# Routing 256 tokens to 16 experts from unscaled tokens, with two more expert slabs resident

## The chip, the cores and the metric

The kernel runs on one NeuronCore of one Trainium2 chip. The metric is device time in microseconds (us) of one execution. Before the change it is 2014.5 us, the median of 3 runs (2012.81 to 2023.87).

## The reference

Two transformer blocks run one after the other on 256 tokens of width 1024, all in fp32. The first (diffusion-style block with a Hyena branch, differential attention and two feed-forward halves) and the mixing half of the second (RWKV-7, banded attention) are the same in both kernels. The change lies in the last stage of the second block, an expert-choice mixture of experts. Cut to what matters:

```python
def expert_choice_moe(h, w_router, w_gate, w_up, w_down):     # h = rms_norm(x, norm_ffn_g)
    cap = CAPACITY_FACTOR * T // N_EXPERTS                    # 2 * 256 // 16 = 32 tokens for each of 16 experts
    affinity = softmax(h @ w_router)                          # 256 x 16, over the experts
    top_vals, top_idx = top_k(swapaxes(affinity, 1, 2), cap)  # for each expert its 32 best tokens
    xs = h[top_idx]
    hid = silu(xs @ w_gate) * (xs @ w_up)                     # 1024 -> 1024 for each expert
    ys = (hid @ w_down) * top_vals
    return zeros_like(h).at[top_idx].add(ys)
x = x + merged @ w_out                                        # "wout" below
x = x + expert_choice_moe(...); return rms_norm(x, norm_final_g)
```

`rms_norm(x, g)` is `x * rsqrt(mean(x*x) + eps) * g`: one factor per token, one per feature.

## The kernel before

Activations are held transposed, feature on the partition and token on the free axis: `x[:, k, token]` with k = 0 to 7. Every engine runs a program written out by hand; semaphores order them. Weights come from memory in slabs of 128 x 2048 fp32 (1 MiB). SyncE (SP) issues all slab loads, in order, and each waits until what held its place in on-chip memory (the "arena", 23 pages of one slab) is used up.

The experts have 192 slabs: 16 experts x 3 matrices x 4. TensorE (PE) uses them in 48 steps of 4 slabs (`group_product`): 4 experts at once, 32 rows each. 24 slabs have places of their own: 16 in `ex_flat` (`EX_RING`), 3 "late" ones of two halves (`ex_late`, `EX_LATE` = 3), 5 in `ex_next`, which reuse pages of slabs 0 to 4. The other 168 come as 42 transfers of 4 slabs into a ring of 4 places (`ex_step`). The first 19 can be loaded before any expert product; from `ex_next` on, each load waits on `ex_started`, which PE raises by GROUP = 4 at the first matmul of each step. The first ones wait for 2 * GROUP, that is, for the second step to begin.

Ahead of the experts, in the order of time:

- `wout` (L935, PE): 16 tiles of 128 features x 128 tokens, first the 8 of tokens 0 to 127, then the 8 of tokens 128 to 255. VectorE (DVE) adds each tile to x (`add_out`, L2958), ScalarE (ACT) squares it (L1830), GpSimd (POOL) sums the squares (L861).
- For each half PE sums the squares over partitions (`stat_of_sum`, L955), ACT takes the root (L1834), DVE the reciprocal (L2249) and writes the normalised tokens h (`normalise`, L2291, 8 instructions).
- PE transposes h for the token copies `htok` (`tokens_out`, L1667), multiplies h by the router (`route`, L1659); DVE takes the maximum over experts (L2973), ACT the exponentials and their sum (L2203), DVE divides (L2977, L2980); PE transposes the affinities to 16 x 256 (L1683).
- DVE finds each expert's 32nd largest value by four rounds of MAX8 and three of MATCH_REPLACE (L2991, L2994), marks what is above or equal to it, numbers the marks by two running sums (L3002, L3008) and writes slot numbers (L3010).
- PE transposes the slots (L1689), DVE makes one-hot matrices OH (L3018), PE gathers the tokens of the first 4 experts with them (`gather`, L1700), and the first expert step begins (L1739).

## Time and profile before

| | before |
|---|---|
| median of 3 runs | 2014.5 us |
| profiled execution, its own time | 2018.64 us |
| span of its trace, first to last instruction | 2016.8 us |
| PE busy | 1793.5 us (89%) |
| DVE busy | 812.7 us (40%) |
| read from memory | 423.56 MB, mean 211 GB/s |
| mean granted TensorE clock | 0.935 of full |

Times in the rows are counted from the span's start. The span is 1.8 us shorter than its execution's own time, which is 4.1 us above the median. A granted clock of 1.00 is 2.4 GHz and 0.50 is 1.2 GHz. An fp32 matmul appears as two MATMUL records, a transpose as one.

### The profile page before, as it was taken

The page shows a single profiled execution, that of the slowest core. Times are in us where ns is not written, and L with a number is a line of the kernel's source. Part 1 is how long each engine was busy: PE and PEld are TensorE (multiplying, and loading weights), DVE is VectorE, ACT ScalarE, POOL GpSimd, SP SyncE. Part 2 cuts the span into 40 slices and gives each one's busy share as a digit, 9 for nine tenths or more (in the row PEclk, how much of TensorE's full clock was granted, in tenths as well). Part 3 has the DMA queues.
Part 4 walks back from the last instruction along what each step waited for, and adds up shares of the span by engine and source line. Part 5 has one row for each costly group of instructions (what it writes and reads, how often), then busy time and mean ns, then how long its engine had stood idle before and what let it go on. Part 6 is the DMA issues. An engine that isn't in the chain of part 4 may idle for free.

```text
span 2016.8 us, 29059 instructions
## 1 busy us (share of the span) xinstructions
PE 1793.5 (89%) x12002; PEld 1378.5 (68%) x12002; DVE 812.7 (40%) x1643; ACT 307.2 (15%) x704; POOL 103.2 (5%) x116
## 2 busy tenths in 40 slices
PE   7999999999999999999999999999997775566655
PEld 2788888888884887769999998888777221121212
DVE  4766667964431131734674247532534010000001
ACT  2200000011210011412111124212322000000000
POOL 2000000010100000001000003511001000000000
PEclk9999999999999999999999999989998877787877
DMA  8343335955441113126545853000367899999996
GB/s 358 139 139 125 130 130 192 350 188 188 150 142 63 63 64 125 63 84 209 201 170 188 292 188 113 19 22 24 146 273 291 348 431 432 431 431 432 431 431 256
DMA packets 46320, 426.10 MB, mean 211 GB/s; under 512 B 5283, under 2 KB 5764, under 8 KB 14988
## 3 DMA queue, kind: packets, MB, share of 16 engines
q1 hardware_dynamic: 36576, 387.04, 49.3%
q10 hardware_dynamic: 9644, 37.59, 5.2%
q8 instruction: 79, 1.29, 0.3%
q14 instruction: 21, 0.17, 0.0%
HBM read 423.56 MB, written 1.05 MB: 211 GB/s over the span
## 4 chain that ended last, share of the span: by engine, by line
PE 30%; DMA 19%; DVE 3%; POOL 2%; issue 1%; ACT 1%; SPq 0%; POOLq 0%; DVEq 0%; ACTq 0%
DMA arena<-experts_ring_dram 19%; PE bank L935 14%; PE bank L1110 6%; PE bank L1489 3%; PE bank L1739 2%; PE bank L1321 1%; DVE arena L2843 0%; PE bank L1592 0%; PE bank L1640 0%; POOL rstd L861 0%; PE bank L1371 0%; PE bank L1700 0%; DVE rstd L2249 0%; POOL arena L916 0%; PE bank L1566 0%
## 5 line engine op out<-in xcount | busy, mean ns | idle before, releaser
L935 PE MATMUL bank<-arena 128*128 128x256 f32 (+2 forms) x3552 | 684.0, 354 | 6.7 <-DVE arena L2694 2.0
L935 PEld LDWEIGHTS bank<-arena 128*128 128x128 f32 x3552 | 582.9, 192 | 98.4 <-issue 33.2
L1739 PE MATMUL bank<-arena 128*32 128x512 f32 x1536 | 247.3, 804 | 157.2 <-DMA arena<-experts_ring_dram 153.9
L1739 PEld LDWEIGHTS bank<-arena 128*32 128x32 f32 x1536 | 66.2, 142 | 332.8 <-issue 330.2
L1059 PE MATMUL bank<-arena 128*128 128x256 f32 x880 | 193.9, 379 | 0.0
L1059 PEld LDWEIGHTS bank<-arena 128*128 128x128 f32 x880 | 167.3, 190 | 23.0 <-issue 0.5
L1110 PE MATMUL bank<-arena 128*128 128x128 f32 x1064 | 119.0, 275 | 0.0
L1110 PEld LDWEIGHTS bank<-arena 128*128 128x128 f32 x1064 | 118.9, 192 | 0.0
L3037 DVE TENSOR_TENSOR arena<-arena,bank 128x512 f32<-128x512 f32 x8 | 5.5, 687 | 247.9 <-PE bank L1739 247.9
L861 POOL TENSOR_TENSOR rstd<-sq 128x128 f32<-128x128 f32 (+2 forms) x9 | 6.7, 741 | 1252.7 <-ACT sq L1830 1252.7
L2413 DVE SCALAR_TENSOR_TENSOR arena<-arena 128x1024 f32<-128x1024 f32 x56 | 68.4, 1221 | 0.0
L1489 PE MATMUL bank<-arena 64*64 64x64 f32 x2048 | 62.6, 221 | 0.9 <-POOL arena L916 0.7
L1489 PEld LDWEIGHTS bank<-arena 64*64 64x64 f32 x2048 | 61.7, 137 | 1.8 <-POOL arena L916 1.4
L3043 DVE COPY arena<-bank 128x512 f32<-128x512 f32 x4 | 2.8, 692 | 146.1 <-PE bank L1739 146.1
L1202 PE MATMUL bank<-arena 128*128 128x256 f32 x256 | 55.6, 379 | 0.0
L1202 PEld LDWEIGHTS bank<-arena 128*128 128x128 f32 x256 | 48.6, 190 | 7.0 <-issue 0.5
L1830 ACT ACTIVATE sq<-bank 128x128 f32<-128x128 f32 (+1 forms) x48 | 14.9, 311 | 251.8 <-PE bank L935 249.5
L2412 DVE SCALAR_TENSOR_TENSOR fh<-arena 128x1024 f32<-128x1024 f32 x36 | 44.1, 1224 | 11.4 <-DMA arena<-ada_rest_dram 8.9
L1321 PE MATMUL bank<-arena 128*128 128x128 f32 x384 | 47.2, 279 | 1.1 <-DVE arena L2281 1.0
L1321 PEld LDWEIGHTS bank<-arena 128*128 128x128 f32 x384 | 44.6, 192 | 3.1 <-DVE arena L2281 2.9
L1888 ACT ACTIVATE arena<-bank 128x256 f32<-128x256 f32 x22 | 8.3, 382 | 227.0 <-PE bank L1059 227.0
L1830 ACT ACTIVATE sq<-arena 128x128 f32<-128x128 f32 (+2 forms) x80 | 29.1, 371 | 85.8 <-DVE arena L2958 47.0
(400 smaller groups left out, 1854.5 us busy)
## 6 DMA issues: line engine op xcount, KB each, us to landing
arena<-dense_dram SPq DMA_DIRECT2D x167, 1024.0 KB, 4.9
arena<-experts_ring_dram SPq DMA_DIRECT2D x41, 4096.0 KB, 26.9
arena<-ada_rest_dram ACTq DMA_DIRECT2D x56, 512.0 KB, 4.9
arena<-experts_dram SPq DMA_DIRECT2D x21, 1024.0 KB, 9.0
arena<-ada_head_dram SPq DMA_DIRECT2D x8, 1024.0 KB, 23.5
arena<-experts_ring_dram SPq DMA_DIRECT2D x2, 2048.0 KB, 25.4
arena<-experts_dram SPq DMA_DIRECT2D x6, 512.0 KB, 11.6
arena<-tokens_dram ACTq DMA_DIRECT2D x1, 2048.0 KB, 20.4
```

What stands on the lines that cost most here:

```text
L861: ins = nc.gpsimd.tensor_tensor(acc, square_slot(r, 0, n) if j == 1 else acc, square_slot(r, j, n), add)
L935: ins = mm(out, lhsT=w, rhs=rhs(k), start=k == 0, stop=k == k_tiles - 1)
L1059: ins = mm(ps[b][:, o:o + T], lhsT=lhs(k), rhs=rhs(k), start=k == 0, stop=k == 3)
L1110: ins = mm(ps[b][:, o:o + P], lhsT=lhs(k), rhs=rhs(k), start=k == 0, stop=k == 3)
L1202: ins = mm(ps[tt][:, 0:256], lhsT=h1[:, k, tt * P:tt * P + P], rhs=ring_wide[slot][:, k, :], start=k == 0, stop=k == KD - 1)
L1321: ins = mm(ps[b][:, o:o + P], lhsT=w, rhs=h[:, k, half * P:half * P + P], start=k == 0, stop=k == KD - 1)
L1489: ins = mm(out[r64, H * hd:H * hd + H], lhsT=lhs[r64, 8 * d + hd, :], rhs=eye2[r64, :] if rhs is None else rhs[r64, 8 * d + hd, :], start= ...
L1739: ins = mm(ps[banks[half]][32 * e:32 * e + 32, :], lhsT=lhs[:, 2 * kp + par, CAP * e:CAP * e + CAP], rhs=slab[e][par][:, half * 512:half * ...
L1830: A(square_slot(r, j, n), src, ACT.Square).then_inc(ready, 1)
L1888: A(in_up[s][:, 0, :], ps[a][:, 0:T], ACT.Copy).then_inc(in_copied, 1)
L2412: stt(scratch[:, :], w, 1.0, cond_wide[:, 0:D], mult, mult, accum_out=ada_acc[:, 2 * t:2 * t + 1])
L2413: stt(w, w, 1.0, cond_wide[:, D:2 * D], mult, mult, accum_out=ada_acc[:, 2 * t + 1:2 * t + 2]).then_inc(ada_used, 1)
```

## The change

The router and the token copies no longer read normalised tokens. The norm's weight is multiplied into the router matrix once (POOL, `router_scaled`) and into a diagonal `gdiag` with which PE makes the token copies; the per-token factor is a column of 128 values (`token_scale`) that is applied as a scale in the exponential, in the maximum and in the copy to `htok`. `normalise` of both halves goes. The sums of squares come out as columns of 128 tokens (`stat_column`). The first half's route moves into `wout`. The top-k reads the affinities in place, the ties are numbered by one running sum over "above" followed by "equal", 512 wide, and PE adds the two parts while transposing. The last two feature blocks of the first gather come after the fourth expert step. Five slabs are "late" (two halves lie in the small buffers `sil` and `sq`), three in `ex_next`, so 21 can be resident ahead of the first expert product instead of 19; the ring places rotate.

```diff
-EX_LATE = 3
+EX_LATE = 5
...
-           ("route", {0: 1, 1: 1, 2: 1}), ("htok", {5: 2, 6: 2}), ("gather0", {5: 1, 6: 1}),
+           ("route", {7: 1, 0: 1, 1: 1, 2: 1}), ("htok", {5: 2, 6: 2}), ("gather0", {5: 1, 6: 1}),
...
-        ex_next = [page(i, SLAB) for i in (11, 12, 13, 14, 19)]
-        ex_step = [page(i, GROUP * SLAB) for i in (15, 0, 19, 11)]
+        ex_next = [page(i, SLAB) for i in (11, 12, 13)]
+        ex_step = [page(i, GROUP * SLAB) for i in (19, 15, 0, 11)]
         ex_flat = [page(i, SLAB) for i in EX_PAGES]
-
-        ex_late = [[page(5, D), page(5.5, D)], [page(4.5, D), page(8.5, D)], [page(6, D), page(6.5, D)]]
...
+        ex_late = [[page(5, D), page(5.5, D)], [page(6, D), page(6.5, D)], [page(4.5, D), sil[:, :]],
+                   [page(8, D), page(8.5, D)], [page(10.5, D), sq[:, :]]]
...
-        OHW_g = page(10.5, 256, P)
-        OHT = page(10.625, 256)
+        gdiag = page(10, 1024, P)
+        ones2 = page(4, 2 * T)[0:N_EXP]
+        OHW_g = rstd[:, 0:T].rearrange("p (t n) -> p t n", n=P)
+        OHT = rstd[:, T:2 * T]
...
+        over, slot = fh[0:N_EXP, 0:2 * T], fh[0:N_EXP, 2 * T:4 * T]
...
-            got(sp, "wout", 3, 3)
-            expert(12, 13, 14, 15)
             expert_late(1)
-            for half in range(2):
-                got(sp, "htok", 5 + half, 1)
+            sp.wait_ge(mix_ready, 2)
             expert_late(2)
-
-            for n in range(5):
-                sp.wait_ge(ex_started, 3 * GROUP if n == 4 else 2 * GROUP)
+            for m in range(N_DENSE - RING, N_DENSE):
+                if m < N_DENSE - 1:
+                    sp.wait_ge(slab_started, m + 2)
+                else:
+                    got(sp, "wout", 3, 3)
+                expert(EX_RING - RING + m % RING)
+            expert_late(3)
+            sp.wait_ge(full[4], norm_fill(14) + 1)
+            expert_late(4)
+
+            for n in range(3):
+                sp.wait_ge(ex_started, 2 * GROUP)
                 sp.dma_start(ex_next[n], dram["experts"][EX_RING + EX_LATE + n]).then_inc(ex_next_in[n], 16)
 
...
-            for j, used in enumerate((4, 5, 7, 7)):
+            for j, used in enumerate((3, 4, 5, 7)):
                 step(j, dram["experts_ring"][j], GROUP * used)
...
-            sum_squares(13, P)
-            sum_squares(14, P)
+            pool.wait_ge(router_in, 16)
+            nc.gpsimd.tensor_tensor(router_v, router_v, c("nffn", 0, 8).unsqueeze(2).to_broadcast([P, KD, N_EXP]), mult)\
+                .then_inc(router_scaled, 1)
+            got(pool, "batt", 7, 0)
+            nc.gpsimd.tensor_tensor(gdiag, ident.unsqueeze(1).to_broadcast([P, KD, P]),
+                                    c("nffn", 0, 8).unsqueeze(2).to_broadcast([P, KD, P]), mult).then_inc(gdiag_ready, 1)
+            sum_squares(13, P, KD - 1)
+            sum_squares(14, P, KD - 1)
...
+            def stat_column(r):
+
+                ready, used, at = sums(r)
+                pe.wait_ge(used, 7 * at + 7)
+                pe.wait_ge(evac[4], norm_fill(r))
+                mm(ps[4][:, 0:1], lhsT=sum_slot(r, P), rhs=ones[:, 0:1], start=True, stop=False)
+                pe.wait_ge(ready, KD * at + KD)
+                mm(ps[4][:, 0:1], lhsT=square_slot(r, KD - 1, P), rhs=ones[:, 0:1], start=False, stop=True)\
+                    .then_inc(full[4], 1)
...
+            def route(tt, lo=0, hi=KD):
+                b = (7, 0)[tt]
+                if lo == 0:
+                    take(pe, "route", b, 0)
+                for k in range(lo, hi):
+                    evacuated(pe, "wout", k % 4, 2 * tt + k // 4)
+                    ins = mm(ps[b][:, 0:N_EXP], lhsT=x[:, k, tt * P:tt * P + P],
                              rhs=router_v[:, k, :], start=k == 0, stop=k == KD - 1)
-                return ins
+                if hi == KD:
+                    ins.then_inc(full[b], 1)
+
+            def affinities_out(tt):
+                pe.wait_ge(aexp, tt + 1)
+                if tt == 0:
+                    take(pe, "route", 1, 0)
+                ins = nc.tensor.transpose(ps[1][0:N_EXP, tt * P:tt * P + P], tiny[:, 32 + 16 * tt:48 + 16 * tt], ident)
+                if tt:
+                    ins.then_inc(full[1], 1)
...
                 for q_ in range(4):
-                    ins = nc.tensor.transpose(ps[5 + half][:, q_ * P:q_ * P + P],
-                                              h[:, half * 4 + q_, tt * P:tt * P + P], ident)
+                    f = half * 4 + q_
+                    ins = mm(ps[5 + half][:, q_ * P:q_ * P + P], lhsT=x[:, f, tt * P:tt * P + P], rhs=gdiag[:, f, :],
+                             start=True, stop=True)
...
-            pe.wait_ge(h_ready, 8 * KD)
+            def wout_norms(t):
+                if t == KD:
+                    stat_column(13)
+                elif t == KD + 2:
+                    pe.wait_ge(router_scaled, 1)
+                    route(0)
+
+            by_halves("wout", KD, mix2, wout_norms)
+            affinities_out(0)
+            route(1, 0, KD - 1)
+            stat_column(14)
+            route(1, KD - 1, KD)
+            pe.wait_ge(gdiag_ready, 1)
             tokens_out(0)
-            stat_of_sum(14, P)
             tokens_out(1)
-            pe.wait_ge(router_in, 16)
-            take(pe, "route", 0, 0)
-            route(0)
-            route(1).then_inc(full[0], 1)
+            affinities_out(1)
             tokens_out(2)
-            pe.wait_ge(aexp, 2)
-            take(pe, "route", 1, 0)
-            for t2 in range(2):
-                ins = nc.tensor.transpose(ps[1][0:N_EXP, t2 * P:t2 * P + P], tiny[:, 32 + 16 * t2:48 + 16 * t2], ident)
-            ins.then_inc(full[1], 1)
             tokens_out(3)
             pe.wait_ge(slot_ready, 1)
             take(pe, "route", 2, 0)
             for tt in range(2):
-                ins = nc.tensor.transpose(ps[2][:, tt * N_EXP:tt * N_EXP + N_EXP], fh[0:N_EXP, tt * P:tt * P + P],
-                                          ident[0:N_EXP, 0:N_EXP])
+                for part in range(2):
+                    o = part * T + tt * P
+                    ins = mm(ps[2][:, tt * N_EXP:tt * N_EXP + N_EXP], lhsT=slot[:, o:o + P],
+                             rhs=ident[0:N_EXP, 0:N_EXP], start=part == 0, stop=part == 1)
             ins.then_inc(full[2], 1)
...
+            def gather(stage, k, i, lo=0, hi=KD):
...
-            gather("gather0", 0, 0)
+            gather("gather0", 0, 0, 0, 6)
...
+                        if first:
+                            gather("gather0", 0, 0, 6, KD)
...
-            group(0)
+            group(0, first=True)
...
+            def affinity(tt):
...
+                b = (7, 0)[tt]
+                A(tiny[:, 32 + 16 * tt:48 + 16 * tt], ps[b][:, 0:N_EXP], ACT.Exp, bias=tiny[:, 16 + tt:17 + tt],
+                  scale=tiny[:, 24 + tt:25 + tt], accum_out=tiny[:, 20 + tt:21 + tt]).then_inc(evac[b], 1)
...
             for half in range(2):
                 for j in range(KD):
                     evacuated(act, "wout", j % 4, 2 * half + j // 4)
                     square(13 + half, j, x[:, j, half * P:half * P + P], P)
-                root(13 + half, P)
-
-            act.wait_ge(nm_ready, 2 * HEADS + 1)
-            for tt in range(2):
-                ins = A(tiny[:, 32 + 16 * tt:48 + 16 * tt], ps[0][:, 16 * tt:16 * tt + 16], ACT.Exp,
-                        bias=tiny[:, 16 + tt:17 + tt], accum_out=tiny[:, 20 + tt:21 + tt])
-            ins.then_inc(evac[0], 1)
+                    if half and j == 4:
+                        affinity(0)
+                    elif half and j == 5:
+                        A(tiny[:, 1:2], eps[:, 0:1], ACT.Sqrt)
+                act.wait_ge(full[4], norm_fill(13 + half) + 1)
+                A(sd[:, half:half + 1], ps[4][:, 0:1], ACT.Sqrt, bias=eps[:, 0:1], scale=1.0 / D).then_inc(evac[4], 1)
+            affinity(1)
             for n in range(4):
                 tt, half = n // 2, n % 2
                 got(act, "htok", 5 + half, tt)
-                A(htok[:, tt, half * 512:half * 512 + 512], ps[5 + half][:, :], ACT.Copy).then_inc(evac[5 + half], 1)
+                A(htok[:, tt, half * 512:half * 512 + 512], ps[5 + half][:, :], ACT.Copy, scale=tiny[:, 24 + tt:25 + tt])\
+                    .then_inc(evac[5 + half], 1)
             got(act, "gather0", 5, 0)
```

PE, from the last tiles of wout to the first expert steps, of the kernel before (`L1667` makes token copies, `L1659` is the router, `L1683` the affinities, `L1689` the slots, `L1700` the gather, `L1739` the experts):

```order
L935 MATMUL bank<-arena 128x128 x72
L955 MATMUL bank<-rstd,small 128x128
L935 MATMUL bank<-arena 128x128 x56
L1667 MATMUL bank<-small,arena 128x128 x4
L955 MATMUL bank<-rstd,small 128x128
L1667 MATMUL bank<-small,arena 128x128 x4
L1659 MATMUL bank<-router,arena 128x16 x16
L1667 MATMUL bank<-small,arena 128x128 x4
L1683 MATMUL bank<-small,tiny 16x128 x2
```

And of the changed kernel (`L950` is wout, `L1669` and `L1671` the column of sums, `L1680` the router, `L1689` the affinities, `L1698` the token copies):

```order
L950 MATMUL bank<-arena 128x128 x72
L1669 MATMUL bank<-small,rstd 128x1
L1671 MATMUL bank<-small,sq 128x1
L950 MATMUL bank<-arena 128x128 x16
L1680 MATMUL bank<-router,arena 128x16 x8
L950 MATMUL bank<-arena 128x128 x40
L1689 MATMUL bank<-small,tiny 16x128
L1680 MATMUL bank<-router,arena 128x16 x7
L1669 MATMUL bank<-small,rstd 128x1
L1671 MATMUL bank<-small,sq 128x1
L1680 MATMUL bank<-router,arena 128x16
L1698 MATMUL bank<-arena 128x128 x8
```

The router product of the first half now stands between the tiles of wout, that of the second half in front of the token copies, and the second transposition of affinities (a further L1689) follows the last row.

SP, from the last dense slab to the first ring transfer, before (`L779` and `L783` are the resident and the late slabs, `L819` ex_next, `L823` the ring):

```order
L788 DMA arena<-dense_dram 128x2048 [waits slab_started] x3
L779 DMA arena<-experts_dram 128x2048 [waits full3]
L779 DMA arena<-experts_dram 128x2048 x3
L783 DMA arena<-experts_dram 128x1024 x2
L783 DMA arena<-experts_dram 128x1024 [waits full6,full5]
L783 DMA arena<-experts_dram 128x1024
L819 DMA arena<-experts_dram 128x2048 [waits ex_started] x5
```

And now (`L782` and `L786` are the resident and the late slabs, `L828` ex_next):

```order
L791 DMA arena<-dense_dram 128x2048 [waits slab_started] x3
L786 DMA arena<-experts_dram 128x1024 x2
L786 DMA arena<-experts_dram 128x1024 [waits mix_ready]
L786 DMA sil<-experts_dram 128x1024
L782 DMA arena<-experts_dram 128x2048 [waits slab_started] x3
L782 DMA arena<-experts_dram 128x2048 [waits full3]
L786 DMA arena<-experts_dram 128x1024 x2
L786 DMA arena<-experts_dram 128x1024 [waits full4]
L786 DMA sq<-experts_dram 128x1024
L828 DMA arena<-experts_dram 128x2048 [waits ex_started] x3
```

Two late slabs and three of the four resident ones moved ahead of the end of wout (`full3`), and three loads instead of five are left behind the wait on `ex_started`.

## Rows read from the trace of the kernel before

**Rows 1.** The page's chain that ended last, by engine and line.

```profile
PE 30%; DMA 19%; DVE 3%; POOL 2%; issue 1%; ACT 1%; SPq 0%; POOLq 0%; DVEq 0%; ACTq 0%
```

**Rows 2.** The chain in order of time: start, us, what.

```profile
1997.05 1.92 PE bank L1739 x16
```

**Rows 3.** Timeline of SP's queue: start, us from first to last issue, operation.

```profile
1541.32 2.01 SPq L779 DMA_DIRECT2D arena<-experts_dram  x4
...
1571.46 3.76 SPq L819 DMA_DIRECT2D arena<-experts_dram  x5
```

**Rows 4.** Stretches: us, busy of PE, PEld, DVE, ACT, POOL, PEclk, DMA share, GB/s.

```profile
1530.00:1541.00 11.00, 11.00 (x101) 11.00 (x100) 4.69 (x15) 1.83 (x6) 2.72 (x6) 1.00 0.35 142
...
1560.00:1567.00 7.00, 6.73 (x36) 6.61 (x39) 1.15 (x4) 1.88 (x2) 0.00 (x0) 0.54 0.00 0
...
1700.00:1900.00 200.00, 125.32 (x780) 44.08 (x776) 13.48 (x22) 7.25 (x11) 0.00 (x0) 0.79 1.00 431
```

**Rows 5.** Timeline of the routing, from wout's last add to the top-k.

```profile
1541.12 0.60 PE L1667 MATMUL bank<-small,arena 128*128 128x128 f32 x4
...
1543.07 0.37 ACT L1834 ACTIVATE sd<-bank,eps 128x128 f32<-128x128 f32 x1 [1.11 <-PE bank L955]
...
1543.30 4.61 PE L1659 MATMUL bank<-router,arena 128*128 128x16 f32 x32
1543.45 1.28 ACT L2203 ACT_TABLE_LOAD   x1
...
1544.55 2.19 DVE L2291 SCALAR_TENSOR_TENSOR arena<-arena,col_sb,rstd 128x128 f32<-128x128 f32 x8
...
1548.38 0.27 ACT L2203 ACTIVATE tiny<-bank,tiny 128x16 f32<-128x16 f32 x1 [3.65 <-DVE tiny L2975]
1548.55 0.19 ACT L2203 ACTIVATION_READ_ACCUMULATOR tiny<-bank,tiny 128x1 f32 x1
...
1551.12 0.41 DVE L2986 COPY fh<-bank 16x256 f32<-16x256 f32 x1 [1.51 <-PE bank L1683]
```

**Rows 6.** Groups of 1541 to 1572 us by form: busy us, mean ns | idle before.

```profile
L3008 DVE TENSOR_TENSOR_SCAN sq<-fh,sq 16x256 f32<-16x256 f32 x1 | 0.7, 678 | 0.0
...
L1683 PE MATMUL bank<-small,tiny 128*16 128x128 f32 x2 | 0.6, 421 | 0.0
...
L3018 DVE TENSOR_TENSOR arena<-small,sil 128x128 f32<-128x128 f32 x2 | 0.5, 290 | 0.0
...
L3010 DVE TENSOR_TENSOR fh<-sq 16x256 f32<-16x256 f32 x1 | 0.4, 411 | 0.0
...
L2999 DVE TENSOR_SCALAR sq<-fh,sil 16x256 f32<-16x256 f32 x1 | 0.3, 339 | 0.0
```

**Rows 7.** Timeline of PE from the slots to the first expert steps, and a later gather.

```profile
1559.06 0.39 PE L1689 MATMUL bank<-small,fh 16*128 16x16 f32 x2 [7.13 <-DVE fh L3010]
...
1560.27 6.75 PE L1700 MATMUL bank<-arena 128*128 128x128 f32 x32 [0.81 <-DVE arena L3018]
...
1566.95 17.37 PE L1739 MATMUL bank<-arena 128*32 128x512 f32 x160
...
1652.38 3.84 PE L1700 MATMUL bank<-arena 128*128 128x128 f32 x32
```

**Rows 8.** Half-microsecond stretches about falls and rises of the granted clock (columns as in Rows 4).

```profile
1545.50:1546.00 0.50, 0.50 (x6) 0.50 (x5) 0.50 (x3) 0.00 (x0) 0.00 (x0) 0.93 0.96 393
...
1566.00:1566.50 0.50, 0.50 (x4) 0.50 (x4) 0.00 (x0) 0.00 (x0) 0.00 (x0) 0.59 0.00 0
...
1590.00:1590.50 0.50, 0.50 (x8) 0.22 (x4) 0.00 (x0) 0.00 (x0) 0.00 (x0) 0.70 2.12 918
```

**Rows 9.** Timeline of PE: the product that began at the low clock.

```profile
1587.56 4.98 PE L1739 MATMUL bank<-arena 128*32 128x512 f32 x32 [3.23 <-DMA arena<-experts_dram]
```

**Rows 10.** Timeline of ScalarE at an earlier change of table.

```profile
1483.30 1.28 ACT L2192 ACT_TABLE_LOAD   x1
1484.60 0.63 ACT L2192 ACTIVATE arena<-fh 128x512 f32<-128x512 f32 x1
```

**Rows 11.** Timeline of GpSimd, last masks of the scan stage.

```profile
1373.91 2.50 POOL L916 TENSOR_TENSOR arena<-arena 128x512 f32<-128x512 f32 x2 [3.13 <-PE bank L1489]
```

More of the change, by code:

```diff
@@ L1745, in group_product, with group @@
                             ins.then_inc(full[banks[half]], 1)
-            def group(i, last=False):
+            def group(i, last=False, first=False):
                 take(pe, "moe", 2, i * 2)
@@ L2971, in _ @@
[L2971 to L2980 removed]
+            aff = tiny[:, 32:64].rearrange("p (t e) -> p t e", e=N_EXP)
@@ new lines, in token_scale, with logit_maximum @@
+            def token_scale(tt):
+                dve.wait_ge(evac[4], norm_fill(13 + tt) + 1)
+                do(V.reciprocal(tiny[:, 24 + tt:25 + tt], sd[:, tt:tt + 1]))
+            def logit_maximum(tt):
+                b = (7, 0)[tt]
+                got(dve, "route", b, 0)
+                do(V.tensor_reduce(tiny[:, 16 + tt:17 + tt], ps[b][:, 0:N_EXP], AXX, mx_op))
+                settle()
+                ts_(tiny[:, 16 + tt:17 + tt], tiny[:, 16 + tt:17 + tt], tiny[:, 24 + tt:25 + tt], -1.0, mult, mult)\
+                    .then_inc(nm_ready, 1)
@@ new lines, in affinity @@
+            def affinity(tt):
+                evacuated(dve, "route", (7, 0)[tt], 0)
+                do(V.reciprocal(tiny[:, 20 + tt:21 + tt], tiny[:, 20 + tt:21 + tt]))
+                settle()
+                ts_(aff[:, tt, :], aff[:, tt, :], tiny[:, 20 + tt:21 + tt], None, mult).then_inc(aexp, 1)
+            do(V.memset(ones2, 1.0))
+            for n in range(2 * KD):
+                add_out(n)
+                if n == KD + 1:
+                    token_scale(0)
+                elif n == KD + 3:
+                    logit_maximum(0)
+                elif n == KD + 5:
+                    affinity(0)
@@ L2981, in _ @@
+            token_scale(1)
+            logit_maximum(1)
+            affinity(1)
             E16 = slice(0, N_EXP)
-            affT, work, slot = fh[E16, 2 * T:3 * T], fh[E16, 3 * T:4 * T], fh[E16, 0:T]
-            gt, eq, run, sel = (sq[E16, i * T:i * T + T] for i in range(4))
-            top, n_gt, room = rt[E16, 480:488], rt[E16, 488:489], rt[E16, 489:490]
+            affT, work, top = ps[1][E16, 0:T], fh[E16, 3 * T:4 * T], tiny[E16, 8:16]
             got(dve, "route", 1, 0)
-            do(V.tensor_copy(affT, ps[1][E16, 0:T]))
@@ L2987, in _ @@
-            V.tensor_copy(work, ps[1][E16, 0:T]).then_inc(evac[1], 1)
+            for i in range(CAP // 8):
+                do(V.max(top, work if i else affT))
+                settle()
+                if i + 1 < CAP // 8:
+                    do(V.match_replace(work, top, work if i else affT, -1.0))
+                    settle()
+            do(ts_(over[:, 0:T], affT, top[:, 7:8], None, ALU.is_gt))
+            ts_(over[:, T:2 * T], affT, top[:, 7:8], None, ALU.is_equal).then_inc(evac[1], 1)
@@ L2988, in _ @@
             evacuated(dve, "route", 1, 0)
             settle()
-            for i in range(CAP // 8):
-                do(V.max(top, work))
-                settle()
-                if i + 1 < CAP // 8:
-                    do(V.match_replace(work, top, work, -1.0))
-                    settle()
-            do(V.memset(ones2, 1.0))
-            do(ts_(gt, affT, top[:, 7:8], 0.0, ALU.is_gt, add, accum_out=n_gt))
-            do(ts_(eq, affT, top[:, 7:8], None, ALU.is_equal))
-            settle()
```

93 lines of the change are left out of this document (30 added, 63 removed).

## The prediction, made before the changed kernel was run

> **What bounds the kernel now.** First the chain that ended last: by engine it is PE for 30% and DMA for 19%, so two bounds follow one another [rows 1]. Then the stretches: from 1700 to 1900 us the DMA engines are busy for 1.00 of the time at 431 GB/s while PE is busy for 125 of 200 us; the experts are bound by their weights [rows 4]. From 1560 to 1567 us the DMA share is 0.00: memory is idle, since every place is full and SP waits for PE's first expert steps [rows 4]. SP's queue shows the gate open at 1571.46, when `ex_next` is issued [rows 3]. The last of the weights has landed and PE's last step starts at 1997.05 [rows 2]. So the time is: the gate (1571.46) + 173 slabs of stream (5 and 168; 425.6 us) + a tail of 19.7 us to the span's end of 2016.8, which the change leaves alone. A slab is 1.0486 MB, at 431 GB/s 2.43 us. Only two things can move the end: when the gate opens, and how many slabs are still to come then. Faster or slower steps behind it hide in the stream.
>
> **Slabs.** 171 instead of 173 are left behind the gate: -2 x 2.43 = -4.9 us. Condition: the 21 slabs ahead of it have landed in time. DMA is busy only 0.35 of 1530 to 1541 us [rows 4], and the SP rows of the order put two late slabs and three resident ones there. At wout's end three remain, 7.3 us of transfer, the last released some 2.4 us later; they are in by about 1552, 14 us ahead of the gate. No dense load is queued behind them. Behind the gate three slabs last 7.3 us, and the ring's first transfer is released one product later (about 4 us), so the stream has no hole unless the clock is low there, when the next product is some 7 us off and the hole is under 1 us.
>
> **The gate, term by term.** wout's end, W, is 1541.1 before, where PE's first token copy stands [rows 5].
>
> (a) W itself. The first half's route puts 16 MATMULs into wout's second half. They load 128-column weights; at the high clock 32 such records take 3.84 us [rows 7], 0.12 each: 1.9 us. The column of sums has four records where there were two: +0.2. W moves by +2.1, to 1543.2, since PE has no gap there (11.00 busy of 11.00, [rows 4]). Between 0 and twice the term bound it.
>
> (b) From W to the top-k. Before it is 1551.12 - 1541.12 = 10.0 [rows 5], with root, a table load, the reciprocal, 2.19 us of normalising, router, exponentials, a token copy ahead of the transposition. Now: one transposition and 14 router records (1.8), four records of the column (0.5), the root of one column (0.25, from 0.37 for 128 columns), the table load for the exponential 1.28 [rows 5], which stood beside the normalising and now is on the path, the exponential 0.27 and its accumulator 0.19, two small vector operations of about 0.2, and one transposition with its landing 0.35. That is 1.8 + 0.5 + 0.25 + 1.3 + 0.45 + 0.45 + 0.35 = 5.1. Reciprocal and maximum (three small ones) lie beside the table load. The two token copies ahead of the transposition are 16 records, 1.9 us, from W + 2.5 to W + 4.4, against affinities at W + 4.75: covered by 0.35 us at the high clock; at the low one (6.75 us for 32 records, 0.21 each, [rows 7]) it costs +1.1. Term: -4.9.
>
> (c) Top-k to slots. Before 1551.12 to 1559.06, 7.9 us [rows 5, 7]. MAX8 and MATCH_REPLACE stay at 3.3. Gone are two copies (0.41 each), a memset, one sum, three steps on 256. Now two comparisons from the bank (0.34 in on-chip memory; 0.4 each as the bank copy has it), a running sum over 512 (0.68 for 256; less 0.14 fixed, twice the rest: 1.2), a product over 512 (0.41 for 256: 0.7) [rows 6], and 0.1 of waits: 3.3 + 0.8 + 1.2 + 0.7 + 0.1 = 6.1. Term: -1.8. If the comparison from the bank cost as much as a running sum, +0.5; if the scan had no fixed part, +0.15.
>
> (d) Slots to gather. Before 1559.06 to 1560.27 [rows 7], 1.2 us, two transpositions (0.39), a copy and two one-hot products (0.29 each, [rows 6]). Now 8 records with weight loads at the low clock of up to 0.2, 1.35 with landing, and the products read the bank: 0.6, no copy. 1.9, term +0.7; at the high clock +0.1.
>
> (e) Gather to the gate. Before 11.2 us: 6.7 of gather, 4.5 for the first product until the second has begun and SP issues [rows 7, 3]. Now 24 of 32 records come first. The clock decides: it was low until 1566.4, 6.2 us after PE began the gather at 1560.27 [rows 7, 8]. In the other case near it, the product that began at 1587.56 at 0.50, it rose within 1590.0 to 1590.5, 2.7 us on [rows 8, 9]. Taking the middle, 4.5: 21 records at 0.21, 3 at 0.12, 4.8 + 4.5 = 9.3, term -1.9. With a rise at 6.2 the term is -1.1, with the high clock throughout 2.9 + 4.5 = 7.4, -3.8; with the low one to the gate 5.1 + 9.0 = 14.1, +2.9.
>
> Hidden: the last quarter of the gather and a wait of about 1 us for its copy stand before the fifth step; SP needs that step's start only when 7 slabs are already queued. The weighted one-hots are made for each group while DVE waits for products. GpSimd's `gdiag` of 128 x 1024 is 4 products of 128 x 512, which take 1.25 us each [rows 11]: 2.5 us for 1024 columns, early in the attention stage, beside PE's own work; 0, or up to +2.5 if it holds DVE there.
>
> Sum: gate 2.1 - 4.9 - 1.8 + 0.7 - 1.9 = -5.8, slabs -4.9: -10.7 us. Against the profiled execution, 2018.64 - 10.7 = 2007.9, and its span 2016.8 - 10.7 = 2006.1; the median of the runs is 4.1 us below the profiled one, so 2014.5 - 10.7 = 2003.8 us.
>
> **A rule weighed.** Term (b) puts one change of table on the path, and row and page differ on its price. At 1483.30 a load takes 1.28 us and the next activation starts at 1484.60 [rows 10], so the whole change costs 1.30. The Trainium skill, "ScalarE: Activation LUTs", section "What ACT_TABLE_LOAD costs", adds a drain of about 1380 ns to the load, 2.66 us for every change of set; an estimate from that page puts the same term 1.4 us higher. The row shows no such drain, and I go by the row.
>
> **Rivals.**
> - *The clock stays high through the gather.* PE now has less idle time before it. For it: PE's idle stretch ahead of the slots shrinks from 7.1 us [rows 7] to about 5. Against: the clock fell before at 1545.95, while PE was still busy with router products [rows 8]. Then (e) is -3.8 and (d) +0.1: 2.5 us less, 2001.3.
> - *The table change costs more than its row.* One such mechanism is a drain between root and load, which here would lie wholly ahead of the exponential. The row against it is above; its size, as bounded by one more load time (1.28), gives 2005.1.
> - *The two slabs gain nothing,* because they land late or the stream has a hole as long as they are: for it, they are issued last of all; against, 14 us of room. 2003.8 + 4.9 = 2008.7. The same time comes out if the shorter routing is lost to waits and only the slabs pay.
> - *The 16-column router products pull the clock down inside wout* (the other side). For it: the clock fell in the midst of such products [rows 8]. Price: the 5 tiles left are 80 records at 0.21 in place of 0.12, +7.2; route, column and token copies +2.9 (18 records, and (b)'s 1.1 for the copies); a low clock up to the gate +4.8 against (e). Together +14.9: 2018.7, slower than before. It decides from 10.7 us, which means low from the 11th tile on to the gate. Against: only 1.9 us of such products stand there, with full 128-column work before and behind; before, they had gone on for 2.7 us since 1543.30 [rows 5] and came after gaps of PE.
>
> **How the numbers follow.** Forecast 2003.8, 70%; its own range, from the clock's rise (-1.9 to +0.8 in (e)) and the 0.5 to 1 us left open in (a) to (d), is 2001 to 2007. Clock high 12%, table 4%, slabs or routing without gain 9%, clock falls in wout 5%. The range to hold the time 8 in 10: 2000.0 to 2009.5, with the runs' own scatter in it. A difference of 0.5% is 10 us, which is about what a measurement of this kernel can tell from no change; the bound, 2004.4, runs close by the forecast. A little over half of its 70% lies below it, 40, and the high clock's 12, with 2 of the table's: faster 0.54. The rest of these with slabs and half of the last rival is the same, 0.42; slower by as much 0.04.
>
> **What would show it.** SP's first issue of `ex_next` near 1565.7 (three loads, where five stood at 1571.46), and the last products 168 + 3 slabs later, near 1986.4. wout's end near 1543.2, the first MAX8 5.1 us later, slots at 6.1 after that. In the stretches DMA idle for longer ahead of the gate, and full at 431 GB/s behind it. The forecast is wrong if the gate is not 4 to 8 us earlier, if the clock falls before wout's end, or if DMA shows holes between the gate and the first ring transfer.

## The result, and the profile after

The changed kernel takes 2009.24 us (median of 20 runs, 2000.34 to 2017.35), the kernel before in the same comparison 2017.51; the ratio is 0.9962, 95% interval 0.9950 to 0.9974, or 7.7 us less. Forecast was 2003.8, 10.7 less. Three more comparisons of the same pair, below, gave 0.9947, 0.9963 and 0.9972; the mean of the four is 0.9961, 7.9 us less. So the sign is right, the predicted size is about a third too large, and the gain stays under 0.5% (10 us), the bound that the forecast ran close by. The time lies just inside the range that was to hold it (2000.0 to 2009.5) and outside the forecast's own 2001 to 2007; against the median of 2014.5 that the forecast stood on it is only 5.3 us less.

The profiled run of the changed kernel took 2004.48 us, its span is 2002.4. That is 14.4 below the span before, but 3.9 of it come before the stretch that the change shortens: the first `wout` tile with 128-column weights starts 3.9 us earlier. In the four profiles taken of the kernel before, this start lies between 1506.13 and 1514.29, in the six of the changed kernel between 1504.56 and 1511.91: it differs by 7 to 8 us from execution to execution of one and the same kernel. So all readings below are taken from that tile, called S. First the timeline of TensorE (start, us, operation) in the changed kernel, with the routing on the other engines; line numbers are those of the changed kernel (L1689 affinities and scale, L1725 slots, L1736 gather, L1776 expert products):

```profile
1508.32 16.34 PE L950 MATMUL bank<-arena 128*128 128x128 f32 x144 [0.97 <-DVE arena L2739]
...
1539.24 0.27 PE L1689 MATMUL bank<-small,tiny 128*16 128x128 f32 x1
...
1541.46 0.26 ACT L2248 ACTIVATE sd<-bank,eps 128x1 f32<-128x1 f32 x1 [1.38 <-PE bank L1671]
...
1541.73 1.28 ACT L2236 ACT_TABLE_LOAD   x1
...
1543.03 0.36 ACT L2236 ACTIVATE tiny<-bank,tiny 128x16 f32<-128x16 f32 x1
...
1544.32 0.42 DVE L3040 MAX8 tiny<-bank 16x8 f32<-16x256 f32 x1 [0.37 <-PE bank L1689]
...
1547.66 0.47 DVE L3045 TENSOR_SCALAR fh<-bank,tiny 16x256 f32<-16x256 f32 x1
...
1548.56 1.21 DVE L3049 TENSOR_TENSOR_SCAN fh<-arena,fh 16x512 f32<-16x512 f32 x1
1549.81 0.68 DVE L3051 TENSOR_TENSOR fh<-fh 16x512 f32<-16x512 f32 x1
...
1550.54 1.34 PE L1725 MATMUL bank<-small,fh 16*128 16x16 f32 x8 [4.37 <-DVE fh L3051]
...
1552.45 5.49 PE L1736 MATMUL bank<-arena 128*128 128x128 f32 x24 [0.58 <-DVE arena L3057]
...
1557.87 13.97 PE L1776 MATMUL bank<-arena 128*32 128x512 f32 x128
```

Against [rows 5] and [rows 7]: root, table load, exponential and accumulator now stand in a row, and the 2.19 us of normalising are gone; MAX8 starts 5.1 us behind `wout`'s end (1539.24), the slots 6.2 later, the gather 1.9 later. SP's queue (start, us from first to last issue), the answer to [rows 3], with the gate open:

```profile
1562.42 1.28 SPq L828 DMA_DIRECT2D arena<-experts_dram  x3
```

The chain that ended last, in order of time, the answer to [rows 2]: last step and first scatter.

```profile
1982.94 1.92 PE bank L1776 x16
...
1985.72 3.69 PE bank L1826 x16
```

From S to the gate are 54.10 us, where the kernel before had 59.25; from the gate to the last step 420.52 (425.59); from there to the end 19.46 (19.75). The stretches (columns as in [rows 4]) show the gate's wait in its new place, and the stream unchanged behind it:

```profile
1541.00:1552.00 11.00, 6.04 (x47) 5.52 (x46) 6.78 (x20) 4.53 (x8) 0.00 (x0) 0.96 0.96 388
1552.00:1560.00 8.00, 7.54 (x44) 5.86 (x48) 1.33 (x4) 1.88 (x2) 0.00 (x0) 0.63 0.02 7
1560.00:1567.00 7.00, 7.00 (x72) 1.97 (x68) 0.00 (x0) 0.00 (x0) 0.00 (x0) 1.00 0.49 186
...
1700.00:1900.00 200.00, 123.49 (x788) 43.78 (x780) 13.88 (x24) 7.26 (x11) 0.00 (x0) 0.82 1.00 432
```

DMA is busy at a share of 0.96 to 1552 (the resident slabs have landed by about then, as predicted), nearly idle, at 0.02, from 1552 to 1560, and runs at 432 GB/s in the stream, 431 before.

### The profile page after: what moved, and what is told of

It is laid out like the page before. It is cut to its first block, busy times and chain, and to the rows that moved or that the text cites. A ratio compares the mean times of both kernels' runs of the same rounds, so it can differ in the third digit from the quotient of the medians.

```text
span 2002.4 us, 29098 instructions
## 1 busy us (share of the span) xinstructions
PE 1778.4 (89%) x12028; PEld 1375.0 (69%) x12028; DVE 805.8 (40%) x1624; ACT 310.4 (16%) x707; POOL 104.6 (5%) x116
## 4 chain that ended last, share of the span: by engine, by line
PE 30%; DMA 19%; DVE 3%; POOL 1%; issue 1%; ACT 1%; SPq 0%; DVEq 0%; POOLq 0%; ACTq 0%
DMA arena<-experts_ring_dram 19%; PE bank L950 14%; PE bank L1125 6%; PE bank L1504 3%; PE bank L1776 2%; PE bank L1336 1%; DVE arena L2888 0%; PE bank L1607 0%; PE bank L1655 0%; PE bank L1386 0%; POOL rstd L870 0%; PE bank L1488 0%; DVE rstd L2294 0%; PE bank L1736 0%; PE bank L1581 0%
## 5 line engine op out<-in xcount | busy, mean ns | idle before, releaser
L950 PE MATMUL bank<-arena 128*128 128x256 f32 (+2 forms) x3552 | 681.5, 353 | 6.7 <-DVE arena L2739 2.0
L950 PEld LDWEIGHTS bank<-arena 128*128 128x128 f32 x3552 | 580.6, 191 | 97.9 <-issue 33.3
L1776 PE MATMUL bank<-arena 128*32 128x512 f32 x1528 | 235.5, 771 | 162.8 <-DMA arena<-experts_ring_dram 161.9
L1776 PEld LDWEIGHTS bank<-arena 128*32 128x32 f32 x1528 | 64.2, 136 | 326.5 <-issue 322.9
## 6 DMA issues: line engine op xcount, KB each, us to landing
arena<-tokens_dram ACTq DMA_DIRECT2D x1, 2048.0 KB, 21.1
```

The lines of the kernel that those rows point to most:

```text
L950: ins = mm(out, lhsT=w, rhs=rhs(k), start=k == 0, stop=k == k_tiles - 1)
L1776: ins = mm(ps[banks[half]][32 * e:32 * e + 32, :], lhsT=lhs[:, 2 * kp + par, CAP * e:CAP * e + CAP], rhs=slab[e][par][:, half * 512:half * ...
```

## The experiments

Each of these kernels has one profile; all but four were also timed, together with the kernel before on the same chip. "Tail" is the time from the last step's start to the span's end. S, gate and last step are read from the same three rows each time.

**c1_changed.** The changed kernel again.

> The changed kernel itself, beside the kernel before on the same chip. Theory A (the gate opens 5.2 us earlier and 171 slabs are left instead of 173, both read from one pair of traces): 10.2 us less than before, ratio 0.995. Theory B (the saving of the one trace is not typical, since the clock's rise after the gather falls elsewhere in most runs): 7 to 8 us less, ratio 0.996 to 0.9965. In its trace, from wout's last tile to the first load behind the gate: A 23.2 us as in the first trace, B more than 25.

2007.59 against 2016.67, ratio 0.9947 (0.9930 to 0.9964). S to gate 54.93, stream 420.50, tail 19.5. From `wout`'s end to the gate are 24.0 us, between theory A's 23.2 and theory B's 25.

**c2_slabs19.** The new routing, but the 19 resident slabs and five `ex_next` loads of before:

```diff
-EX_LATE = 5
+EX_LATE = 3
...
-        ex_next = [page(i, SLAB) for i in (11, 12, 13)]
-        ex_step = [page(i, GROUP * SLAB) for i in (19, 15, 0, 11)]
+        ex_next = [page(i, SLAB) for i in (11, 12, 13, 14, 19)]
+        ex_step = [page(i, GROUP * SLAB) for i in (15, 0, 19, 11)]
...
```

> Only the new routing; 19 slabs resident and 173 behind the gate, as before the change. If the two slabs pay their transfer time: 4.9 us slower than the changed kernel, so about 5.2 us faster than before. The rival (the two slabs gain nothing, since something else delays the stream): the same time as the changed kernel.

2012.79, ratio 0.9973 (0.9954 to 0.9992), 5.2 us above c1_changed. SP's queue and the chain's last step:

```profile
1564.71 3.76 SPq L825 DMA_DIRECT2D arena<-experts_dram  x5
```

```profile
1990.20 3.53 PE bank L1773 x16
```

S (1510.57) to gate is 54.14, as with 21 slabs, and from the gate to the last step 425.49, as before the change. The two slabs are worth 5.0 us, all of it in the stream. Its tail is 21.1: the last product took 3.53 us where 1.92 stood in [rows 2]. (The intervals of the two ratios overlap; the 5.0 is the traces' figure.)

**c3_warm.** Nine matmuls of 256 columns into an unused bank, while VectorE does the top-k:

```diff
             tokens_out(3)
+            pe.wait_ge(evac[4], norm_fill(14) + 1)
+            for _ in range(9):
+                mm(ps[4][:, 0:T], lhsT=ident, rhs=x[:, 0, :], start=True, stop=True)
             pe.wait_ge(slot_ready, 1)
```

> Nine matmuls of 256 columns, whose results nobody reads, stand in PE's idle time between the last token copy and the slots (4.4 us in the trace, 9 x 0.43 = 3.9 us of work). If the low clock at the gather is what costs, the clock stays at 1.00 until the first product, the gather takes 2.9 us instead of 5.5 and slots to one-hot 0.6 less: gate 3 us earlier, 3 us faster than the changed kernel. The rival (the clock there is hidden, the gate is set by something else): the same time, or slower by what the nine matmuls overrun.

2005.15, ratio 0.9945 (0.9927 to 0.9964). The median is 2.4 below c1_changed, but the ratios are alike (0.9947 there), so timing alone does not show the gain; the traces do. Timeline of TensorE, and SP's gate:

```profile
1552.31 4.05 PE L1722 MATMUL bank<-arena,small 128*128 128x256 f32 x18
...
1556.84 1.06 PE L1728 MATMUL bank<-small,fh 16*128 16x16 f32 x8 [0.48 <-DVE fh L3054]
...
1558.48 2.94 PE L1739 MATMUL bank<-arena 128*128 128x128 f32 x24 [0.58 <-DVE arena L3060]
```

```profile
1565.86 1.28 SPq L828 DMA_DIRECT2D arena<-experts_dram  x3
```

The same 24 gather records take 2.94 instead of 5.49 us, and from the gather to the gate are 7.38 us: the 7.4 that the prediction gave for the high clock. The granted clock was 1.00 from `wout`'s end to the gate. S to gate is 51.24, 3.0 below the changed kernel. So the low clock was all that stood between term (e) and its best bound. Slots to gather, term (d), are 1.64 at this clock, 0.3 more than the prediction's +0.1 makes of it (1.3). The tail was 22.3 in this profile, its first scatter 6.02 us.

**c4_gather8.** The first gather in one piece of 32 records, as before:

```diff
-            gather("gather0", 0, 0, 0, 6)
+            gather("gather0", 0, 0)
...
-                        if first:
-                            gather("gather0", 0, 0, 6, KD)
```

> The first gather whole again ahead of the first product (32 records instead of 24). If the split pays what term (e) counted at the clock of the trace (8 records, 0.21 each at the low clock, 0.12 at the high one): gate 1.0 to 1.7 us later than in the changed kernel, and the time as much longer. If the clock's rise sets the gate rather than the count of records (it comes so long after PE begins): under 0.6 us later.

2009.80, ratio 0.9962 (0.9945 to 0.9978), 2.2 above c1_changed, intervals overlapping. Timeline of TensorE:

```profile
1557.96 6.48 PE L1736 MATMUL bank<-arena 128*128 128x128 f32 x32 [0.58 <-DVE arena L3055]
```

The changed kernel's 24 records took 5.49 us, 0.23 each; the 8 more here took 0.99, 0.12 each: the last records of the long gather already ran at the high clock. From the slots to the gate are 12.82 us, against 11.88 to 12.72 in the six profiles of the changed kernel (mean 12.05). The split is worth between 0.1 and 0.9 us, by one profile of this run, not the 1.7 of 8 records at 0.21; of the two expectations, 1.0 to 1.7 and under 0.6, neither is borne out alone.

**d1_tail and d2_warm_tail.** Matmuls into the same bank between the last step's down-projections, alone and with the nine of c3_warm:

```diff
+                    if last:
+                        if kp == 1:
+                            pe.wait_ge(evac[4], norm_fill(14) + 1)
+                        if kp:
+                            keep_warm(7 if kp < 3 else 5)
```

(`keep_warm(n)` issues n matmuls of the identity by 256 columns, 19 in all.)

> The changed kernel with 19 matmuls of 256 columns into an unused bank, put between the down-projections of the last step, so that TensorE does not idle there. Main theory (part of what the spans differ by is the clock of the tail): the time from the last step's start to the span's end, which was 19.5 us in two profiled runs of the changed kernel and 21.1 and 22.3 in three others where the last product or a scatter ran at the low clock, is 19.5 or less in every run; the median falls by 1 to 2 us against the changed kernel, ratio to before about 0.994. Rival (the tail's clock is set by what came before, not by the idle): tail between 19.5 and 22.3 as before, no change of the median. Second rival: the added matmuls stand in the way of the down-projection, tail over 20.5 and the median 1 us or more later. The gate and the stream stay as they are: gate 54 to 55 us behind the first wout tile, last step 420.5 us behind the gate.

> The same matmuls in the last step, and 9 matmuls of 256 columns ahead of the slots' transposition as in the run that showed the gate at 51.2. Main theory: the two gains add: gate 51 to 52 us behind the first wout tile, stream 420.5, tail 19.5 or less; 13 to 15 us below the kernel before, ratio about 0.993. Rival (a clock kept high at one place is taken back at another, as the scatter of 6.02 us in the run with the 9 matmuls alone suggests): gate 51 to 52, but the tail over 21 again or a fall in the first products, and the time within 1 us of the changed kernel's.

d1_tail 2007.54, ratio 0.9958 (0.9942 to 0.9973), 1.7 below the changed kernel beside it (d4); d2_warm_tail 2004.96, 0.9951 (0.9934 to 0.9968), 4.3 below, with intervals that overlap d4's. That is 11.6 below the kernel before and not the expected 13 to 15. Tails 19.5 in both; S to gate 54.11 and 51.25.

**d3_route_out.** The first half's router products out of `wout` and behind it:

```diff
-                elif t == KD + 2:
-                    pe.wait_ge(router_scaled, 1)
-                    route(0)
...
-            affinities_out(0)
+            pe.wait_ge(router_scaled, 1)
+            route(0)
             route(1, 0, KD - 1)
...
```

With it move the first exponential, now behind the same table load as the second, and the first transposition of affinities, now behind two token copies.

> The changed kernel with the first half's 16 router matmuls taken out of wout and put behind it, with both exponentials after the same table load. Main theory (a product moved between two places of TensorE's own path costs the same in both): wout ends 1.9 us earlier, and wout's end to the first MAX8 is 1.9 us longer plus 0.2 to 0.5 for a second exponential and its accumulator, 7.2 to 7.5 us in place of 5.1; the gate 54.3 to 55.5 us behind the first wout tile, the time within 1 us of the changed kernel. Rival (the 16-column products cost more beside wout than behind it, or pull the clock down there): gate 53 or earlier. Other rival (with them in front the clock falls sooner, before the slots): gate 56 or later.

2009.62, 0.9969 (0.9957 to 0.9981), the changed kernel beside it 0.9963. Timeline, TensorE and then VectorE:

```profile
1538.04 3.78 PE L1680 MATMUL bank<-router,arena 128*128 128x16 f32 x30
...
1547.16 0.42 DVE L3034 MAX8 tiny<-bank 16x8 f32<-16x256 f32 x1 [1.64 <-PE bank L1689]
...
1553.38 1.06 PE L1724 MATMUL bank<-small,fh 16*128 16x16 f32 x8 [4.10 <-DVE fh L3045]
```

The total is as expected (S 1508.90 to gate 1563.81, 54.91), its parts are not: `wout`'s end to MAX8 took 9.1 us instead of 7.2 to 7.5, since the clock was 0.50 from 1541 to 1547, under the sums and token copies behind the products, and slots to gate took 10.4 instead of 11.9: the slots ran at the high clock, and of the gather only the part up to 1558 at the low one (24 records in 4.36). In this one profile "a product costs the same in both places" held in the sum only because two effects of the clock cancelled.

**d4_changed_again.** The measure for the three above.

> The changed kernel once more, on the chip of the three above, as their measure and to tell how far two measurements of the same pair differ. Main theory: the stretch from the first wout tile to the gate is 54 to 55 us, the stream 420.5, and what lies ahead of wout and behind the last step differs from run to run by the granted clock; ratio to before 0.995 to 0.996, so 8 to 11 us less. Rival (the change costs something ahead of wout, which two profiled runs did not show): the first wout tile 2 us or more later than in the kernel before, ratio 0.997.

2009.26, 0.9963 (0.9948 to 0.9977). S to gate 54.14, stream 420.64, but a tail of 22.4. S is at 1511.63, within what the kernel before has, so the rival of a cost ahead of `wout` is not borne out.

**e1_before_again and e2_before_tail.** The kernel before, and the kernel before with the matmuls of d1_tail.

> The kernel before itself, so that its stretches are known from a second profile: the predicted saving of 10.7 us stands against 7.7, 10.7 and 7.4 measured. Main theory (the stretches gain what they show, and a tail whose clock varies takes part of it back at random): first wout tile to the gate 59 to 60 us, stream 425.6, tail anywhere from 19.5 to 22.5; ratio to itself 0.998 to 1.002. Rival (the kernel before has a faster tail always, since its last step starts in another phase of the granted clock, and the change lost 1 to 3 us there): tail 19.8 or less again. Second rival: the stretch to the gate varies in the kernel before, and its one profiled run was a long one: gate below 58.

> The kernel before with the same added matmuls in its last step as in the run of the changed kernel that had them. Main theory (the tail's clock depends on TensorE's idle time there and not on the change): tail 19.5 to 19.8, median 1 to 2 us below the kernel before, ratio about 0.9993. Rival (only the changed kernel has a tail that falls to the low clock): nothing gained, ratio 1.000 or above. Gate 59 to 60 and stream 425.6 in both.

Before again: 2016.28 against 2015.52 of the same kernel, ratio 1.0002 (0.9990 to 1.0014). S to gate 58.09, below the expected 59 to 60, stream 425.66, tail 19.7. What is 1.2 us shorter than in the first profile shows in the timeline of TensorE (before, again):

```profile
1541.70 3.89 PE L1659 MATMUL bank<-router,arena 128*128 128x16 f32 x32
...
1557.94 6.33 PE L1700 MATMUL bank<-arena 128*128 128x128 f32 x32 [0.81 <-DVE arena L3018]
```

The same router products took 4.61 in [rows 5], the gather 6.75 in [rows 7]. With the added matmuls the kernel before has 2015.76, ratio 0.9997 (0.9988 to 1.0006), S to gate 58.15, tail 19.7: no gain to be seen, though the interval does not exclude the expected 1 to 2 us.

**e3_changed_third and e4_warm_tail_again.**

> The changed kernel a third time, beside the two above. Main theory: gate 54 to 55, stream 420.5, tail 19.5 or 22.4 by the clock; 8 to 10 us below the kernel before, 0.995 to 0.996. Rival (the saving is the predicted 10.7 and the first measurement was low): 0.9947 or less.

> The changed kernel with the 9 matmuls ahead of the slots and those in the last step, once more, to tell its gain over the changed kernel apart from the scatter. Main theory (both gains are real and add): gate 51.2, stream 420.6, tail 19.5, and 3 to 5 us less than the changed kernel of this set, 0.993 to 0.9945 of the kernel before. Rival (the gain of the earlier run was chance): within 1 us of the changed kernel.

Changed 2009.79, 0.9972 (0.9958 to 0.9987), a smaller gain than the expected 0.995 to 0.996. S to gate 54.14, stream 420.5, tail 22.3. With both sets of matmuls 2004.43, 0.9943 (0.9930 to 0.9956), 5.4 below it and clear of its interval, with gate 51.24, stream 420.6 and tail 19.4. The chain's end in e3_changed_third, and in e4_warm_tail_again:

```profile
1986.29 2.43 PE bank L1776 x16
...
1989.56 6.08 PE bank L1826 x16
```

```profile
1984.46 1.92 PE bank L1783 x16
...
1987.25 3.69 PE bank L1838 x16
```

A stretch of e3_changed_third (TensorE's busy us and records, granted clock, DMA share, GB/s) has the scatter at half the clock:

```profile
1990.00:1992.00 2.00, 2.00 (x6) 0.50 0.03 8
```

**f1 and f2, f3 and f4.** Two more profiles of each kernel, for tail and gate.

> The kernel before, one profile, for its tail (last step's start to the span's end: 19.75, 19.73 so far) and for the stretch from the first 128-column wout tile to the gate (59.25, 58.09). Theory A (the low clock in the tail comes with the changed kernel's timing): tail 19.7 to 19.8. Theory B (it is chance, alike in both kernels): as likely 22.5 as 19.7. Gate 58 to 59.3.

> As the run before it: theory A tail 19.7 to 19.8, theory B as likely 22.5; with both looks at 19.7 chance alone (2 of 4 in the changed kernel, 0 of 4 here) has about 1 in 16.

> The changed kernel, one profile, for its tail (19.46, 19.46, 22.39, 22.32 so far). Both theories: 19.5 or about 22.4; over all looks about half of them low. Gate 54.1 to 54.9 behind the first 128-column wout tile, stream 420.5.

> As the run before it: tail 19.5 or about 22.4, gate 54.1 to 54.9, stream 420.5. Two more at 19.5 would leave the loss in the tail at about 1 us in the mean, two at 22.4 at about 2.

In us, all profiles of the two kernels:

| | S to gate | gate to last step | last step to end |
|---|---|---|---|
| before, four | 59.25, 58.09, 58.19, 59.16 | 425.59 to 425.87 | 19.75, 19.73, 19.73, 19.78 |
| changed, six | 54.10, 54.93, 54.14, 54.14, 54.14, 54.13 | 420.50 to 420.79 | 19.46, 19.46, 22.39, 22.31, 19.51, 19.45 |
| difference of means | -4.4 | -5.1 | +0.7 |

In f2_before_look the 32 router products took still longer than in [rows 5]:

```profile
1545.38 5.49 PE L1659 MATMUL bank<-router,arena 128*128 128x16 f32 x32
```

The three differences add up to -8.8 us; the mean of the four timed comparisons is -7.9, which lies in the interval of each of them. The -8.8 lies in three of the four, and outside that of e3_changed_third.

## Why the prediction was right in sign and too large

**Slabs: right.** -4.9 forecast, -5.1 in the stream, and c2_slabs19 gives 5.0 back when they are taken away. They landed by about 1552, ten us ahead of the gate. The rival in which they gain nothing is out.

**(a) `wout`'s end: right.** +2.1 forecast; from S it moved from 28.9 us to 30.92, +2.0. The granted clock was 1.00 up to `wout`'s end in all six profiles of the changed kernel, so the rival with a fall inside `wout` did not occur.

**(b) and (c), `wout`'s end to the slots: right.** 5.1 and 6.1 forecast, 5.1 and 6.2 measured, with little scatter over the profiles; a comparison from the bank cost 0.47 (0.4 forecast), the scan over 512 took 1.21 (1.2). Before, this stretch took 17.9 us in the profile read; the four profiles have 17.2 to 18.8 by where the clock falls among the router products, so it was luck that its one figure lay near their mean, 17.8.

The rule weighed there: the exponential starts 0.02 us after its load of 1.28, and the load 0.01 after the root. 1.30 in all, as in [rows 10]. The Trainium skill, "ScalarE: Activation LUTs", section "What ACT_TABLE_LOAD costs", adds a drain; here the measurement decides against it, and the rival built on a dearer change falls with it.

**(d) and (e), slots to gate: this step failed.** Forecast was +0.7 and -1.9, together -1.2. Measured, all profiles in the order of the table above:

| us | slots to gather, (d) | gather to gate, (e) | slots to gate |
|---|---|---|---|
| before, four | 1.20 to 1.21 | 11.19, 10.77, 10.86, 10.23 | 12.40, 11.97, 12.07, 11.43 |
| changed, six | 1.91, 2.46, 2.33, 2.26, 1.64, 2.00 | 9.97, 10.26, 9.60, 9.66, 10.29, 9.92 | 11.88, 12.72, 11.93, 11.92, 11.93, 11.92 |
| difference of means | +0.9 | -0.8 | +0.1 |

So (d) cost 0.2 more than forecast and (e) gained 1.1 less: together nothing was gained. The term mis-sized is (e). It put 4.5 us between the gather's start and the clock's rise, the middle of two cases, and 0.21 us on a record at the low clock. The half-microseconds about the fall and the rise in the changed kernel's first trace (columns as in [rows 8]) are:

```profile
1551.00:1551.50 0.50, 0.50 (x5) 0.50 (x5) 0.00 (x0) 0.00 (x0) 0.00 (x0) 0.67 0.58 238
...
1557.50:1558.00 0.50, 0.50 (x7) 0.28 (x9) 0.00 (x0) 0.50 (x1) 0.00 (x0) 0.50 0.00 0
1558.00:1558.50 0.50, 0.50 (x8) 0.18 (x11) 0.00 (x0) 0.17 (x1) 0.00 (x0) 1.00 0.00 0
```

Here the rise came at 1558.0, 5.6 us behind the gather's start, and all 24 records ran low, at 0.23 each. In d4_changed_again it came earlier:

```profile
1556.17 5.16 PE L1736 MATMUL bank<-arena 128*128 128x128 f32 x24 [0.58 <-DVE arena L3057]
```

```profile
1560.50:1561.00 0.50, 0.50 (x5) 0.50 (x5) 0.00 (x0) 0.48 (x2) 0.00 (x0) 0.66 0.00 0
```

That is 4.7 us behind the gather's start, yet 24 records still took 5.16 us and not the forecast 4.8. Over the six profiles the rise came 4.7 to 6.2 us behind it. And the 0.21 was the mean of a row whose last records were fast ([rows 7]: 32 in 6.75, with the clock back at 1566.4); a record at the low clock takes 0.23. So the records ahead of the gate took 5.2 to 5.5 us, 0.6 too little in the forecast. Fewer records before the gate means that it is the fast ones, at 0.12, that are moved behind it, so the split gains 0.1 to 0.9 us (c4_gather8) instead of 1.7.

c3_warm confirms the mechanism from the other side: with the clock kept up the stretch from slots to gate is 9.0. The prediction had named this case (7.4 behind the gather) and read TensorE's shorter pause as speaking for it; the pause is indeed shorter (4.4 us ahead of the slots, 7.1 before), but the clock still fell in all six profiles, in the first within 1551.0 to 1551.5, under the slots' transposition. The late rise (6.2) had been priced too, at -1.1: that is the case that came, since 11.2 less 9.95 is 1.2.

**The size of the step "before".** Term (e) took its "before" from one profile. Its gather to gate, 11.2, was the longest of the four (10.2 to 11.2), mean 10.8, which alone is 0.4 of the 1.1 us by which (e) missed.

**The tail: "which the change leaves alone" failed in two of six profiles.** There TensorE ran part of the last step and the first scatter at the low clock, 5.90 and 6.08 us instead of 3.69, and the end came 2.9 us later: +0.7 us in the mean. With matmuls between the down-projections it was 19.5 in three of three profiles, worth 1.7 us by the medians, though with overlapping intervals; without them four of ten were as short, so three of three would come by chance in one case of eight. Whether the change brings this about is not settled. For it: none of four profiles of the kernel before, nor the one with added matmuls, shows it, and these matmuls gained nothing that could be seen there. Against it: two of six beside none of four is well within chance (one in three). The four variants c2, c3, c4 and d3 had tails of 21.1, 22.3, 22.3 and 20.9, each with a product or scatter at the low clock; with them it is six of ten beside none of four (7%), which leans towards the first, but mixes kernels. Why the clock falls in some executions of one and the same kernel was not found either.

**The base.** The forecast stands on a median of 2014.5 from three runs; the four comparisons put the kernel before at 2017.51, 2016.67, 2016.58 and 2015.52. That is 3 of the 5.4 us by which 2003.8 missed 2009.24; the other 2.4 are slots to gate (1.3), the tail (0.7) and some 0.4 that smaller differences and the scatter of one comparison make up. That the time still fell into the range is owed to the range's width: its upper end is 0.3 us away.

**Hidden work.** GpSimd's `gdiag` took 1.90 us at 1433 (2.5 forecast), and S came no later for it than before (1504.56 to 1511.91 against 1506.13 to 1514.29). In the chances one sum is off: with half of the last rival, "the same" adds up to 0.435 and "slower" to 0.025, where 0.42 and 0.04 are written.

**The fast kernel.** The changed kernel with both sets of added matmuls (d2_warm_tail, e4_warm_tail_again) is the fastest here: 2004.96 and 2004.43, ratios 0.9951 and 0.9943 to the kernel before. It is 4.3 and 5.4 us below the changed kernel of the same set, of which the traces show 3.0 ahead of the gate; the intervals of the first pair overlap, those of the second do not.

## What to carry to other kernels

Where a stretch ahead of a gate runs at the low clock, count what is moved from it at the price of its last records, not of its mean: work taken from the end may be the fast part. TensorE's idle time while another engine works on a chain is itself a cost if what follows is on the path; a few matmuls into an unused bank took 3 us off the way to the gate here, more than the rearranged gather did. And a gain of 10 us in 2000 should be read against stretches of several profiles of the kernel before, since one profile misses by 1 us at the very place where the change acts.

## What the runs showed of the hardware

- The granted clock fell at different points of the same instructions in one and the same kernel: the 32 records of the router product took 3.89, 4.61 and 5.49 us. The start of `wout` moved by 8 us between profiles (1506.13 to 1514.29 in the kernel before); whether the clock alone does this is not shown.
- Nine matmuls of 256 columns (18 records, 4.05 us) before the slots kept the clock at the high level through slots and gather in all three profiles that had them: 24 records in 2.94 instead of 5.2 to 5.5 us in the changed kernel.
- A change of ScalarE's table cost its load alone, 1.28 us, with the next activation 0.02 later, also with the root directly ahead of it.
- VectorE read operands of 16 x 256 from a bank at 0.47 us where 0.34 stood in on-chip memory, and a running sum grew from 0.68 to 1.21 us as its row went from 256 to 512.
